# A hybrid block on one core: an identity loaded by itself, one evacuation among the gate activations, and the first pair's roots ahead of its last SiLUs

### What does this kernel compute?

```python
def hybrid_layer(x, n_mix_pre, ..., w_in, conv_a, a_log, dt_bias, ...):
    xn = rmsnorm(x, n_mix_pre)                    # x: 512 x 1024
    proj = xn @ w_in
    qa, ka, va, za, beta_logit, a_dt, qb, kb, vb, gb, gate_a, gate_b = _split_cols(proj, IN_SIZES)
    qkv = jax.nn.silu(causal_depthwise_conv(jnp.concatenate([qa, ka, va], axis=-1), conv_a))   # 4 taps
    qa, ka, va = _split_cols(qkv, (A_QK, A_QK, A_V))
    qa = l2norm(qa.reshape(b, s, A_HEADS, A_DK)) * (A_DK ** -0.5)    # 8 heads of 128
    ka = l2norm(ka.reshape(b, s, A_HEADS, A_DK))
    beta = jax.nn.sigmoid(beta_logit)
    g = -jnp.exp(a_log) * jax.nn.softplus(a_dt + dt_bias)
    oa = chunk_gated_delta_rule(qa, ka, va, beta, g)   # chunks of 64 tokens, triangular inverse
    ...
```

### What was edited?

The identity, the first 128 columns of the constants table, gets a transfer and a semaphore of its own, issued between the first and the second tile of x; TensorE waits for that semaphore instead of the one of the last constants. The evacuation of group 0 moves from behind the gate activations into the middle of them. On ScalarE the SiLUs of blocks 6 and 7 of pair 0 move behind the roots and the exponentials of its `chain_a`; on VectorE the convolution of block 7 moves behind the scaling of k and q there.

```diff
@@ block.sync
             for t in range(NT):
                 ld_x[t].mark(sp.dma_start(XR[:, t, :], T["x"][t * P:(t + 1) * P, :]), "x")
-            ld_const.mark(sp.dma_start(const[:, 0:T["consts"].shape[1]], T["consts"]), "consts")
+                if t == 0:
+                    ld_id.mark(sp.dma_start(const[:, 0:P], T["consts"][:, 0:P]), "ident")
+            ld_const.mark(sp.dma_start(const[:, P:T["consts"].shape[1]], T["consts"][:, P:]), "consts")
             ld_const.mark(sp.dma_start(cols[:, 0:V_N], T["cols"]), "cols")
@@ block.scalar
             s_act.mark(act.activation(stat[0:8, 8:9], cols[0:8, V_ALOG:V_ALOG + 1], ACT.Exp), "alog")
+            evacuate(0)
             s_act.mark(act.activation(u8[0:8, 1, :], u8[0:8, 1, :], ACT.Ln, bias=one[0:8, :]), "ln")
             act.wait_ge(*s_vec("kdiff"))
...
             def after_first(i):
-                evacuate(i)
+                if i:
+                    evacuate(i)
                 split_a(i + 4)
...
                     c_act.mark(act.activation(E[j], E[j], ACT.Exp), f"E{j}.{p}")
+                if p == 0:
+                    for b in (6, 7):
+                        silu(0, b)
                 fill(FILL["root"])
...
             for i in range(8):
                 after_first(i)
-            for b in (6, 7):
-                silu(0, b)
             for p in range(PAIRS):
                 chain_a(p)
@@ block.tensor
-            pe.wait_ge(*ld_const("cols"))
+            pe.wait_ge(*ld_id("ident"))
@@ block.vector
-            conv(0, 7)
...
                     c_vec.mark(dve.scalar_tensor_tensor(y[:, j, :], y[:, j, :], float(A_DK ** -0.5), rinv[:, j, 0, :], ALU.mult, ALU.mult), f"qT{j}.{p}")
+                if p == 0:
+                    conv(0, 7)
                 for j in range(2):
                     dve.wait_ge(*c_pe(f"KK{j}.{p}"))
```

More of the change, by code:

```diff
@@ L239, in build @@
         W = T["w_in"].rearrange("(k p) n -> p k n", p=P)
-        ld_const, ld_small = sig("loaded_const", 16), sig("loaded_small", 16)
+        ld_const, ld_small, ld_id = sig("loaded_const", 16), sig("loaded_small", 16), sig("loaded_ident", 16)
         ld_x = [sig(f"loaded_x{t}", 16) for t in range(NT)]
@@ L853, in _ @@
                 split_a(n)
[L856 to L866, removed]
             def evacuate(i):
@@ L909, in squares @@
                 c_act.mark(act.activation(sq[:, j, 1, :], y[:, 2 + j, :], ACT.Square), f"sqk{j}.{p}")
+            act.wait_ge(*s_pe("proj"))
+            act.wait_ge(*z_pool("pads"))
+            act.activation(ST[32:40, :], psum[2][32:40, :], ACT.Sigmoid)
+            s_act.link(act, act.activation(u8[0:8, 0, :], psum[2][0:8, :], ACT.Identity, bias=cols[0:8, V_DT:V_DT + 1]))
+            s_act.link(act, act.activation(u8[0:8, 1, :], u8[0:8, 0, :], ACT.Abs))
+            s_act.link(act, act.activation(u8[0:8, 1, :], u8[0:8, 1, :], ACT.Exp, scale=-1.0))
+            s_act.mark(act.activation(stat[0:8, 8:9], cols[0:8, V_ALOG:V_ALOG + 1], ACT.Exp), "alog")
+            evacuate(0)
+            s_act.mark(act.activation(u8[0:8, 1, :], u8[0:8, 1, :], ACT.Ln, bias=one[0:8, :]), "ln")
+            act.wait_ge(*s_vec("kdiff"))
+            s_act.mark(act.activation(ST[64:72, :], u8[0:8, 2, :], ACT.Exp), "kd")
+            s_act.mark(act.activation(ST[96:104, :], ST[0:8, :], ACT.Exp), "eg")
             def after_first(i):
-                evacuate(i)
+                if i:
+                    evacuate(i)
                 split_a(i + 4)
```

### What did one profiled run look like?

The page is one execution under the profiler, slowest core; times in us unless marked ns, Lnnn a source line. Parts: engine busy times, 40 slices in busy tenths (PEclk is TensorE's granted clock), DMA queues, the critical chain, the costliest instruction groups (busy, mean ns, idle before and its releaser), DMA issues.

```text
span 2573.3 us, 31308 instructions
## 1 busy us (share of the span) xinstructions
PE 2428.5 (94%) x13392; PEld 1820.3 (71%) x13392; DVE 1108.2 (43%) x1499; ACT 834.7 (32%) x1316; POOL 174.4 (7%) x159
## 2 busy tenths in 40 slices
PE   7999999999999999999999999887999979999997
PEld 5787788877777888878888878764778745444442
DVE  5747475444333424353344462657433631112213
ACT  6444535232233323243333343335422211101001
POOL 0202020211110000000000010210000000000000
PEclk9999999999999999999999999999999989999999
DMA  4112213132232324242222341331322479999995
GB/s 161 66 50 83 79 54 107 51 131 84 79 115 89 134 93 147 95 163 73 94 96 98 107 164 66 115 94 46 109 72 82 194 288 401 427 427 428 428 427 216
DMA packets 116809, 400.96 MB, mean 156 GB/s; under 512 B 6336, under 2 KB 24256, under 8 KB 103744
## 3 DMA queue, kind: packets, MB, share of 16 engines
q1 hardware_dynamic: 112512, 384.28, 39.0%
q0 software_dynamic: 4160, 14.68, 1.6%
HBM read 385.06 MB, written 13.89 MB: 155 GB/s over the span
## 4 chain that ended last, share of the span: by engine, by line
PE 83%; DVE 8%; ACT 4%; DMA 3%; issue 2%; SPq 1%; DVEq 0%; ACTq 0%
PE banks L94 19%; PE banks L96 18%; PE banks L95 18%; PE banks L2128 9%; PE banks L2157 4%; PE banks L2085 2%; PE banks L1694 1%; PE banks L1592 1%; DVE ring_split L88 1%; ACT halves_split L83 1%; DVE work L2896 1%; DMA work<-o_b 1%; PE banks L1598 1%; DMA work<-v_rows 1%; DVE const L2690 1%
## 5 line engine op out<-in xcount | busy, mean ns | idle before, releaser
L88 DVE TENSOR_TENSOR ring_split<-ring,halves_split 128x1024 fp32r<-128x1024 f32 x281 | 352.9, 1267 | 654.2 <-ACT halves_split L83 654.0
L94 PE MATMUL banks<-work_split,ring_split 128*128 128x512 f32 (+1 forms) x1560 | 623.5, 400 | 11.3 <-DVE activations_T_split L88 3.5
L95 PE MATMUL banks<-work_split,halves_split 128*128 128x512 f32 x1512 | 591.2, 391 | 0.0
L96 PE MATMUL banks<-activations_T_split,halves_split 128*128 128x512 f32 x1160 | 454.4, 392 | 0.0
L83 ACT ACTIVATE halves_split<-ring 128x1024 fp32r<-128x1024 f32 x281 | 292.7, 1053 | 313.7 <-PE banks L96 235.9
L94 PEld LDWEIGHTS banks<-work_split,ring_split 128*128 128x128 f32 x1560 | 295.0, 189 | 80.6 <-issue 12.3
L95 PEld LDWEIGHTS banks<-work_split,halves_split 128*128 128x128 f32 x1512 | 285.3, 189 | 56.8 <-issue 1.2
L96 PE MATMUL banks<-ring_split,work_split 128*128 128x512 f32 (+1 forms) x736 | 283.3, 385 | 0.0
L95 PE MATMUL banks<-halves_split,work_split 128*128 128x512 f32 x672 | 261.6, 389 | 0.0
L96 PEld LDWEIGHTS banks<-activations_T_split,halves_split 128*128 128x128 f32 x1160 | 218.9, 189 | 47.2
L96 PEld LDWEIGHTS banks<-ring_split,work_split 128*128 128x128 f32 x736 | 138.2, 188 | 27.9
(11 more groups left out here) (350 smaller groups left out, 3260.4 us busy)
## 6 DMA issues: line engine op xcount, KB each, us to landing
ring<-w_in_in SPq DMA_DIRECT2D x31, 2048.0 KB, 7.8
work<-w_gate_up_in SPq DMA_DIRECT2D x24, 2048.0 KB, 18.0
ring<-w_gate_up_in SPq DMA_DIRECT2D x24, 2048.0 KB, 18.4
ring<-w_down_in SPq DMA_DIRECT2D x20, 2048.0 KB, 10.1
work<-w_down_in SPq DMA_DIRECT2D x9, 2048.0 KB, 14.4
ring<-w_in_in SPq DMA_DIRECT2D x17, 1024.0 KB, 7.7
ring<-w_up_in SPq DMA_DIRECT2D x8, 2048.0 KB, 7.7
halves<-w_gate_up_in SPq DMA_DIRECT2D x8, 2048.0 KB, 19.3
```

Source lines behind the costliest of these rows:

```text
L88: s.mark(dve.tensor_tensor(R(dst), src, R(hi).bitcast(F32), ALU.subtract), what)
L94: pe.matmul(out, R(ll), R(rh), start=start, stop=False)
L95: pe.matmul(out, R(lh), R(rh), start=False, stop=False)
L96: return pe.matmul(out, R(lh), R(rl), start=False, stop=stop)
```

### How fast was the old version?

| | before |
|---|---|
| median time | 2575.72 us (2574.85 to 2578.0) |
| time of the profiled execution | 2575.19 us |
| span of its profile | 2573.3 us |
| TensorE (PE) busy in matmuls | 2428.5 us, 94% |
| VectorE (DVE) busy | 1108.2 us, 43% |
| ScalarE (ACT) busy | 834.7 us, 32% |
| GpSimd (POOL) busy | 174.4 us, 7% |
| chain that ended last | PE 83%, DVE 8%, ACT 4%, DMA 3% |

### What happened to the run time?

Run time went down by 0.51%.

The changed kernel takes 2563.07 us (2560.64 to 2565.26, 6 runs), the kernel before 2576.05 us in the same comparison (2574.85 to 2578.0, 6 runs). The ratio is 0.9949 with a 95% interval of 0.9936 to 0.9962: about 13.0 us less, by the interval 9.8 to 16.5 us. The profiled execution took 2561.61 us, its span is 2559.8 us (2573.3 us before).

A forecast was written before the change was run, and what follows sets the result against it. TensorE was taken to set the pace in the first 130 us; gains at three of its waits, 2.8 + 4.4 + 4.0 = 11.2 us, gave 2564.5 us, range 2560.0 to 2569.5 us.

The forecast's parts named there:

- The start: First wait of TensorE: with the identity there earlier, the 32 transposes start about 3 us earlier, fed by later tiles; 2.8 us.
- The evacuation of group 0: TensorE's wait before group 2: the 2.7 us wait and 1.7 us of work lost at half clock go; 4.4 us.
- its second summand: After the wait before group 2: 3.4 us at half clock, 1.7 us of work lost, counted as gained.
- The roots: TensorE's wait for the scaled k, 7.2 us with its clock: goes, partly returns through the owed convolution; 4.0 us.
- a way to a slower time: Late convolution, SiLU and table load hold TensorE longer, identity's transfer delays x: about 2578 us; chance of slower 0.02.
- Later stages: Behind the three waits: everything simply starts earlier by the sum, 11.2 us, giving 2564.5 us.

### Why the prediction held, and where a step of it was off

The forecast was 2564.5 us, and 2563.07 us were measured, with the direction as forecast. The main cause of the 13.0 us is that TensorE, which sets the pace of most of the first 130 us, lost or shortened three pauses whose gains add up: in the profiles before and after they bring 2.1 us at the start, 4.6 us at group 2 and 4.5 us at the scaled k, 11.2 us together. The parts were also undone one at a time. With the identity back among the constants the kernel took 2566.8 us, with the evacuation of group 0 back behind the gate activations 2566.96 us, and with the roots and convolution 7 back in their old places 2570.09 us. By their ratios to the kernel before, that gives back 2.1, 3.3 and 7.0 us, 12.4 of the 13.1 us, each uncertain by some 4 to 5 us. The profiles are sharper: in each of these kernels the stretches that the undone part did not touch kept the changed kernel's length, 22.10 us from the first matmul of group 0 to the evacuation of group 3 and 63.07 us from there to the evacuation of group 11.

That the profiles' sum meets the forecast of 11.2 us to the tenth is luck: the first term was 0.7 us too high, the other two 0.2 and 0.5 us too low.

**The start, forecast 2.8 us, came to 2.1 us.** This is the step that failed: the forecast was that the identity's own transfer, issued in front of the later tiles of x, may cost some tenths and that these tiles would feed the 32 transposes without a pause. The transposes did start 2.83 us earlier, but the second tile was scaled from 9.05 us instead of 7.43 us, 1.6 us late, and TensorE paused 0.97 us for it. Of the 2.83 us, 2.41 us were left at the end of the transposes and 2.11 us at the first matmul of group 0. ScalarE, which reads each tile first, shows that the tile itself was late: it waited 1.53 us for its transfer, which it did not in the kernel before.

```profile
7.34 1.06 ACT L831 ACTIVATE activations_T<-residual 128x1024 f32<-128x1024 f32 x1 [1.53 <-DMA residual<-x_in]
```

In four profiles with the identity's transfer behind the first tile, the second was scaled from 8.01 to 9.51 us; in one with the transfer behind all four tiles from 7.66 us. Part of the delay is the issue of one more transfer: SyncE issued the second tile at 1.66 us instead of 1.20 us. The rest goes with a lower rate of the transfers (last column, GB/s) in these two windows of the changed kernel; in the kernel before it was 420 and 405 GB/s in the same two.

```profile
4.80:5.60 0.80, 0.00 (x0) 0.00 (x0) 0.00 (x0) 0.77 (x3) 0.00 (x0) 1.00 0.92 261
5.60:6.40 0.80, 0.00 (x0) 0.00 (x0) 0.52 (x2) 0.21 (x1) 0.00 (x0) 1.00 0.83 241
```

The identity, issued at 1.20 us, had landed 3.3 us later, before these windows begin, so that the rate fell behind the small transfer and not while it passed. Why it fell is not shown.

The size of this step also changes from one execution to the next, and in one of the four the transposes ran without a pause. The first matmul of group 0 came at 21.64 to 23.82 us in the four profiles, against 24.61 and 24.94 us in the two with the identity among the constants.

**The evacuation of group 0, which group 2 waited for, forecast 2.7 + 1.7 = 4.4 us, came to 4.6 us in this pair of profiles,** but its second summand, 1.7 us for the lower clock behind the wait, is no fixed price. With the evacuation alone put back behind the gate activations, the wait of 2.7 us came back, the clock stayed at 1.00, and the stretch from group 0 to group 3 grew by 3.0 us only.

**The roots, forecast 4.0 us, came to 4.5 us.** The forecast was that the wait for the scaled k, 7.2 us with its clock, goes and comes back in part, because VectorE still owes convolution 7 ahead of the score masks. It did: the wait fell from 5.5 us to 0.3 us, and TensorE now waits 1.8 us for the masks. But the 4.0 us were not worked out; 7.2 us less the 2.3 us of the convolution are 4.9 us. That VectorE is nearly full behind the roots is not in the lines that the forecast names for it; it holds, with 9.93 us busy of the 10 us from 95.00 us of the kernel before. The table load that the late SiLUs need, which the forecast named as a way to a slower time, ran at 77.81 us in place of one at 121.07 us, and no wait of TensorE ended by it. With that convolution alone put back ahead of the scaling, the wait for the masks vanished, the one for the scaled k was 1.2 us, and the stretch from group 3 to group 11 was 1.3 us shorter still. So ScalarE's order, with the roots no longer behind a SiLU that waits for convolution 7, is worth 5.8 us with the clock, and VectorE's part of the change costs 1.3 us of it. In the timed runs that kernel stood at 2565.01 us, 1.9 us above the changed kernel where the stretch has it 1.3 us below; their intervals overlap, so the times do not confirm the 1.3 us.

**Later stages, forecast simply to start earlier by the sum,** did so up to 512.93 us of the kernel before (11.39 us earlier). The profiled pair ends further apart, 13.5 us in span, mostly because of a clock that fell in one execution and not in the other: at a pause near 1140 us the kernel before lost about 1.7 us and the changed kernel nothing (the next but one section has the rows). The lead was 12.97 us at 1306.63 us of the kernel before; the remaining half microsecond that came later was not followed. Whether the timed medians contain more than the 11.2 us is open, since their interval, 9.8 to 16.5 us, holds that number.

### What carries over to other kernels?

Where one engine sets the pace, look for each of its long waits and ask which instruction of another engine's queue stood ahead of the releasing one without needing to: here two moves on ScalarE were worth 3.0 us (4.6 us where the clock fell too) and 5.8 us (the clock included) without any work being saved. Move only what held the wait; the matching move on VectorE, an engine that is full right behind, gave 1.3 us back in its profile. A small transfer put ahead of large ones can cost more than its bytes: in four executions, with 64 KB in front of it, the next 512 KB tile was scaled 0.6 to 2.1 us later than in the kernel before.

### What did the runs show of the hardware that was not expected?

The same pause of TensorE does not always cost the same clock. Near 1140 us of the kernel before there is a pause of 3.46 us that the change does not touch; in each of these executions TensorE is busy for 6.54 us of the one window and 10.00 us of the next. The windows (us, busy us of TensorE, its weight loads, VectorE, ScalarE and GpSimd, then granted clock, DMA share and GB/s) of the kernel before:

```profile
1140.00:1150.00 10.00, 6.54 (x38) 5.57 (x37) 8.94 (x15) 6.70 (x16) 0.00 (x0) 0.95 0.43 148
1150.00:1160.00 10.00, 10.00 (x77) 10.00 (x76) 3.90 (x6) 2.03 (x3) 0.00 (x0) 0.88 0.17 63
```

of the changed kernel:

```profile
1128.60:1138.60 10.00, 6.54 (x41) 5.58 (x41) 8.91 (x15) 6.59 (x16) 0.00 (x0) 1.00 0.43 149
1138.60:1148.60 10.00, 10.00 (x87) 10.00 (x86) 3.83 (x5) 2.03 (x3) 0.00 (x0) 1.00 0.17 62
```

and of the kernel with the identity back among the constants and the rest of the change kept:

```profile
1131.00:1141.00 10.00, 6.54 (x38) 5.62 (x37) 8.90 (x16) 6.50 (x16) 0.00 (x0) 0.90 0.46 159
1141.00:1151.00 10.00, 10.00 (x68) 10.00 (x68) 3.74 (x4) 2.04 (x3) 0.00 (x0) 0.76 0.14 52
```

Counted as what the clock lacks of 1.00, the three fell short by 0.5 + 1.2 = 1.7 us, by nothing, and by 1.0 + 2.4 = 3.4 us of TensorE's full speed. In the last, the clock fell at about 1139.0 us and TensorE resumed at 1139.74 us, so that about 3.0 us of the 3.4 us were lost work. Three more fell short by 1.7 us (evacuation put back: 0.97 and 0.86; roots and convolution 7 put back: 0.96 and 0.87) and 3.4 us (convolution 7 alone put back: 0.86 and 0.80), although they carry out the same instructions there. With one profile of each kernel this alone could be the kernel's doing. But the mean granted clock also differs between executions of one kernel: in the six of the changed kernel it ran from 0.983 to 0.987. Together with the wait of 2.7 us that lost 1.6 us of clock in one profile and nothing in another, this says that the clock's share of a pause is to be read from several executions.

The Trainium skill, page "TensorE: Matmul & The Clock Gate", section "What's actually happening", says that the monitor behind the gate runs freely and is not reset when a kernel starts, so that the moment of a transition depends on where the work happens to fall. These traces fit it, without proving it: pauses of nearly one length (2.70 us in the kernel before, 2.73 us with the evacuation put back) are followed by a clock of 0.83 over 10 us in the one execution and of 1.00 in the other.
